# Index pages loaded one stage earlier on ScalarE's queue, four score buffers, and samples' sums inside the prompt's steps

## The edit

The page table and the pages of samples 0 to 5 are loaded in the projection: SyncE loads the table, ScalarE reads each page's number from it and issues the page's load, behind its last operation there. Each sample has a page buffer of its own; six lie in a part of the tile "keys" that the projection doesn't use, two in a part that it does, and these two samples' pages are still loaded by SyncE in the scoring stage. Rectified scores have four buffers instead of two. A sample's keys are turned every fourth step instead of every fifth, the samples' sum is made on VectorE behind step 40, and its transposition on TensorE behind step 44; the last copy stays behind the steps.

```diff
--- before.py
+++ after.py
@@ -2223,8 +2223,11 @@
     c = Carver(m.score[:])
     s.score = [c.take(score_width(i)) for i in range(TB)]
     c = Carver(m.resid[:])
-    s.rect = [c.take(1024) for _ in range(2)]
-    s.pages = [c.take(PAGES, IDIM) for _ in range(4)]
+    s.rect = [c.take(1024) for _ in range(4)]
+    at = 2 * N + KT * (IDIM + IH)
+    late = Carver(m.keys[:, :, 0:at])
+    early = Carver(m.keys[:, :, at:])
+    s.pages = [t.take(PAGES, IDIM) for t in (early,) * 6 + (late,) * 2]
     s.keys_t = [c.take(PAGES // 2, PAGE) for _ in range(4)]
     s.rel = c.take(B, PAGES, IH)
     s.ki_rows = c.take(TB, IDIM)
@@ -2277,6 +2280,8 @@
     units = QI_UNITS
     M = IDIM + IH
     place_in(m, 1)
+    s = l1_tiles(m)
+    last_page = m.ins["cache_kidx"].shape[0] - 1
     with nc.Block() as block:
 
         @block.gpsimd
@@ -2289,6 +2294,7 @@
 
         @block.sync
         def _(sp):
+            sp.dma_start(s.table, m.ins["page_table"].rearrange("(a b) j -> a (b j)", a=1)).then_inc(m.dma_b.sem, 16)
             sp.dma_start(m.last_raw, w_in[:, :, IN1_QI + units * P:IN1_QI + units * P + M]).then_inc(m.dma_a.sem, 16)
             for u in range(2, units):
                 load_unit(sp, m, u % 2, u // 2, w_in[:, :, IN1_QI + u * P:IN1_QI + u * P + P])
@@ -2312,6 +2318,12 @@
         @block.scalar
         def _(act):
             last_tile_act(act, m, m.g_mix[1])
+            act.wait_ge(m.dma_b.sem, m.dma_b.at(16))
+            for b in range(6):
+                for j in range(PAGES):
+                    page = act.value_load(s.table[0:1, b * PAGES + j:b * PAGES + j + 1], min_val=0, max_val=last_page)
+                    act.dma_start(s.pages[b][:, j], m.ins["cache_kidx"][bass.ds(page, 1)].rearrange("a p d -> p (a d)")
+                                  ).then_inc(m.page_in[b].sem, 16)
 
         @block.vector
         def _(dve):
@@ -2330,6 +2342,7 @@
     m.pool_a.passed(1)
     m.pe_a.passed(1)
     m.dma_a.passed(16)
+    m.dma_b.passed(16)
     m.x_stored.passed(16)
     norm_passed(m)
     units_passed(m, units)
@@ -2339,7 +2352,7 @@
 
     nc = m.nc
     m.left.close()
-    s = l1_tiles(m)
+    s = m.l1
     x = m.proj
     W = IDIM + IH
     half = TB // 2
@@ -2399,15 +2412,12 @@
 
         @block.sync
         def _(sp):
-            sp.dma_start(s.table, m.ins["page_table"].rearrange("(a b) j -> a (b j)", a=1)).then_inc(m.dma_a.sem, 16)
             sp.wait_ge(m.dve_a.sem, m.dve_a.at(1))
             sp.dma_start(m.outs["p_kidx"].rearrange("b (t p) d -> p (b t) d", p=P), s.ki_rows).then_inc(m.stored.sem, 16)
             sp.dma_start(m.outs["s_kidx"].rearrange("b a d -> (b a) d"), s.ki_smp).then_inc(m.stored.sem, 16)
-            sp.wait_ge(m.dma_a.sem, m.dma_a.at(16))
 
     m.pe_a.passed(3)
     m.dve_a.passed(1)
-    m.dma_a.passed(16)
 
 
 def phase_index(m):
@@ -2419,17 +2429,17 @@
     steps = [(i, h) for i in range(2, TB) for h in range(IH)]
     turned, logits = m.ps[6], m.ps[7]
     last_page = m.ins["cache_kidx"].shape[0] - 1
-    first, gap = 3, 5
+    first, gap = 3, 4
+    sum_at, turn_at = 40, 44
+    n_rect = len(rect)
     with nc.Block() as block:
 
         @block.sync
         def _(sp):
-            for b in range(B):
-                if b >= 4:
-                    sp.wait_ge(m.pe_c.sem, m.pe_c.at(b - 3))
+            for b in range(6, B):
                 for j in range(PAGES):
                     page = sp.value_load(s.table[0:1, b * PAGES + j:b * PAGES + j + 1], min_val=0, max_val=last_page)
-                    sp.dma_start(pages[b % 4][:, j], m.ins["cache_kidx"][bass.ds(page, 1)].rearrange("a p d -> p (a d)")
+                    sp.dma_start(pages[b][:, j], m.ins["cache_kidx"][bass.ds(page, 1)].rearrange("a p d -> p (a d)")
                                  ).then_inc(m.page_in[b].sem, 16)
 
         @block.tensor
@@ -2460,7 +2470,7 @@
                     pe.wait_ge(m.dve_d.sem, m.dve_d.at(b))
                 for j in range(PAGES // 2):
                     last = nc.tensor.transpose(turned[:, j * PAGE:(j + 1) * PAGE],
-                                               pages[b % 4][:, 2 * j:2 * j + 2].rearrange("p j d -> p (j d)"), m.ident[:])
+                                               pages[b][:, 2 * j:2 * j + 2].rearrange("p j d -> p (j d)"), m.ident[:])
                 last.then_inc(m.pe_c.sem, 1)
 
             def key_logits(b):
@@ -2479,20 +2489,21 @@
                     turn_keys((n - first) // gap)
                 if n >= first + 3 and (n - first - 3) % gap == 0 and (n - first - 3) // gap < B:
                     key_logits((n - first - 3) // gap)
-            pe.wait_ge(m.dve_e.sem, m.dve_e.at(1))
-            nc.tensor.transpose(turned[0:SB, 0:PAGE], s.tok_score.rearrange("p b j -> p (b j)"), m.ident[:]
-                                ).then_inc(m.pe_b.sem, 1)
+                if n == turn_at:
+                    pe.wait_ge(m.dve_e.sem, m.dve_e.at(1))
+                    nc.tensor.transpose(turned[0:SB, 0:PAGE], s.tok_score.rearrange("p b j -> p (b j)"), m.ident[:]
+                                        ).then_inc(m.pe_b.sem, 1)
 
         @block.scalar
         def _(act):
             for n, (i, h) in enumerate(steps):
                 act.wait_ge(m.pe_a.sem, m.pe_a.at(n + 1))
-                if n >= 2:
-                    act.wait_ge(m.dve_a.sem, m.dve_a.at(n - 1))
+                if n >= n_rect:
+                    act.wait_ge(m.dve_a.sem, m.dve_a.at(n - n_rect + 1))
                 w = score_width(i)
                 for c in range(0, w, 512):
                     e = min(w, c + 512)
-                    last = nc.scalar.activation(rect[n % 2][:, c:e], m.ps[2 * (n % 3) + c // 512][:, 0:e - c], ACT.Relu)
+                    last = nc.scalar.activation(rect[n % n_rect][:, c:e], m.ps[2 * (n % 3) + c // 512][:, 0:e - c], ACT.Relu)
                 last.then_inc(m.act_a.sem, 1)
 
         @block.vector
@@ -2530,28 +2541,31 @@
                     dve.wait_ge(m.pe_d.sem, m.pe_d.at(b - 3))
                 V.tensor_copy(keys_t[b % 4].rearrange("p j k -> p (j k)"), turned).then_inc(m.dve_d.sem, 1)
 
+            def token_scores():
+                dve.wait_ge(m.pe_d.sem, m.pe_d.at(B))
+                V.tensor_scalar(s.rel.rearrange("p b j h -> p (b j h)"), logits, 0.0, None, ALU.max)
+                V.drain()
+                V.tensor_tensor(s.rel, s.rel, s.w_all.unsqueeze(2).to_broadcast([P, B, PAGES, IH]), ALU.mult)
+                V.drain()
+                V.reduce_sum(s.tok_score.rearrange("p b j -> p (b j)"), s.rel.rearrange("p b j h -> p (b j) h"), AX_X
+                             ).then_inc(m.dve_e.sem, 1)
+
             for n, (i, h) in enumerate(steps):
                 dve.wait_ge(m.act_a.sem, m.act_a.at(n + 1))
                 V.drain()
                 w = score_width(i)
                 if h == 0:
-                    ins = V.tensor_scalar(s.score[i], rect[n % 2][:, 0:w], s.w_tok[:, i, h:h + 1], None, ALU.mult)
+                    ins = V.tensor_scalar(s.score[i], rect[n % n_rect][:, 0:w], s.w_tok[:, i, h:h + 1], None, ALU.mult)
                 else:
-                    ins = V.scalar_tensor_tensor(s.score[i], rect[n % 2][:, 0:w], s.w_tok[:, i, h:h + 1], s.score[i],
+                    ins = V.scalar_tensor_tensor(s.score[i], rect[n % n_rect][:, 0:w], s.w_tok[:, i, h:h + 1], s.score[i],
                                                  ALU.mult, ALU.add)
                 ins.then_inc(m.dve_a.sem, 1)
                 if n == 1:
                     weights_and_new()
                 if n >= first and (n - first) % gap == 0 and (n - first) // gap < B:
                     keep_keys((n - first) // gap)
-            dve.wait_ge(m.pe_d.sem, m.pe_d.at(B))
-            flat_rel = s.rel.rearrange("p b j h -> p (b j h)")
-            V.tensor_scalar(flat_rel, logits, 0.0, None, ALU.max)
-            V.drain()
-            V.tensor_tensor(s.rel, s.rel, s.w_all.unsqueeze(2).to_broadcast([P, B, PAGES, IH]), ALU.mult)
-            V.drain()
-            V.reduce_sum(s.tok_score.rearrange("p b j -> p (b j)"), s.rel.rearrange("p b j h -> p (b j) h"), AX_X
-                         ).then_inc(m.dve_e.sem, 1)
+                if n == sum_at:
+                    token_scores()
             dve.wait_ge(m.pe_b.sem, m.pe_b.at(2))
             V.tensor_copy(s.page_score[:, 0:PAGE], turned[0:SB, 0:PAGE])
```

## The program it belongs to

```python
q, k, v, qi, ki, wi = split_cols(rms_norm(x, norm_mix[1]) @ w_in1, IN1_SIZES)
ki_past = cache_kidx[page_table].reshape(db, past_len, IDX_DIM)      # samples only
logits = jnp.einsum('bqhd,bsd->bqhs', qi, ki_all) * (IDX_DIM ** -0.5)
score = jnp.einsum('bqhs,bqh->bqs', jax.nn.relu(logits), wi * (IDX_HEADS ** -0.5))
score = jnp.where(visible[None], score, -jnp.inf)
_, idx = lax.top_k(score, topk)
```

## The kernel as it stood

| | before |
|---|---|
| time, median of 3 (us) | 2848.54 (2847.07 to 2848.57) |
| time of the profiled execution (us) | 2846.56 |
| its span (us) | 2844.9 |
| TensorE busy, share of the span | 94% |
| VectorE, ScalarE, GpSimd busy | 39%, 20%, 42% |
| mean granted TensorE clock, of full speed | 0.94 |
| granted clock in each 4 us window from 1404 to 1436 us | 0.50 |
| VectorE's widest scoring step, 1024 columns, mean (us) | 1.28 |
| TensorE's waits for index pages (weight load's row) | 20.7 us in 7 waits |

### One profiled run, no edit

One profiled execution on the slowest core, in us unless ns is written; L12 is line 12 of the kernel. 1 busy time (PEld: TensorE's weight loads), 2 busy tenths in 40 slices (PEclk: granted clock), 3 DMA queues, 4 the chain that ended last, 5 costly groups with the idle time before them and its releaser, 6 DMA issues. The chain is left out here.

```text
span 2844.9 us, 43405 instructions
## 1 busy us (share of the span) xinstructions
PE 2686.9 (94%) x16469; PEld 2570.0 (90%) x16469; DVE 1100.2 (39%) x2395; ACT 563.5 (20%) x1011; POOL 1189.0 (42%) x1520
## 2 busy tenths in 40 slices
PE   7999789999999999999779988998999999999998
PEld 7999668999999999999648986878999999999998
DVE  6958356232121121224369884651332121121223
ACT  3010144111010010111045524540211010010112
POOL 5544203655455554565203301000555555465552
PEclk9999878999999999999789987995999999999998
DMA  6543534111111111113012213004211111111111
GB/s 199 104 86 89 155 87 144 57 45 45 45 51 45 44 47 49 44 44 108 22 40 85 90 58 107 1 4 139 88 38 52 44 45 50 47 44 44 47 49 67
DMA packets 291412, 188.45 MB, mean 66 GB/s; under 512 B 41030, under 2 KB 281290, under 8 KB 290522
## 3 DMA queue, kind: packets, MB, share of 16 engines
q1 hardware_dynamic: 266742, 175.65, 20.5%
q10 hardware_dynamic: 24548, 11.20, 2.7%
HBM read 151.84 MB, written 34.98 MB: 66 GB/s over the span
## 5 line engine op out<-in xcount | busy, mean ns | idle before, releaser
L403 POOL TENSOR_TENSOR w_hi<-w_raw,ones 128x256 fp32r<-128x256 f32 x720 | 619.4, 891 | 1357.8 <-PE ps L414 1228.4
L406 POOL TENSOR_TENSOR w_lo<-w_raw,w_hi 128x256 fp32r<-128x256 f32 x720 | 528.2, 764 | 25.6
L414 PE MATMUL ps<-next_hi,w_hi 128*128 128x344 f32 x1920 | 420.0, 328 | 13.6 <-PEq L1904 9.0
L414 PE MATMUL ps<-out_x_hi,w_hi 128*128 128x344 f32 x1920 | 409.3, 322 | 6.9 <-DVE out_x_lo L1941 6.9
L414 PE MATMUL ps<-next_lo,w_hi 128*128 128x344 f32 x1920 | 414.3, 325 | 0.0
L414 PE MATMUL ps<-next_hi,w_lo 128*128 128x344 f32 x1920 | 411.2, 323 | 0.0
L414 PE MATMUL ps<-out_x_lo,w_hi 128*128 128x344 f32 x1920 | 409.0, 321 | 0.0
L414 PE MATMUL ps<-out_x_hi,w_lo 128*128 128x344 f32 x1920 | 406.8, 320 | 0.0
L1966 DVE TENSOR_TENSOR resid<-ps,resid 128x344 f32 (+1 forms) x240 | 108.9, 509 | 707.3 <-PE ps L414 707.3
L414 PEld LDWEIGHTS ps<-next_hi,w_hi 128*128 128x128 f32 x1920 | 329.1, 192 | 15.3 <-issue 14.3
L414 PEld LDWEIGHTS ps<-next_lo,w_hi 128*128 128x128 f32 x1920 | 331.3, 192 | 0.0
(11 more groups left out here) (549 smaller groups left out, 2836.6 us busy)
## 6 DMA issues: line engine op xcount, KB each, us to landing
w_raw<-in_w_up SPq DMA_DIRECT2D x64, 512.0 KB, 4.0
w_raw<-in_w_down SPq DMA_DIRECT2D x64, 512.0 KB, 4.0
w_raw<-in_w_in SPq DMA_DIRECT2D x36, 512.0 KB, 4.2
resid_spill<-resid SPq DMA_DIRECT2D x2, 4128.0 KB, 13.4
ml_inputs<-in_ring SPq DMA_DIRECT2D x16, 516.0 KB, 3.0
resid<-resid_spill SPq DMA_DIRECT2D x4, 2064.0 KB, 7.6
w_raw<-in_w_out SPq DMA_DIRECT2D x16, 512.0 KB, 4.5
keys<-in_cache_k SPq DMA_DIRECT2D x64, 128.0 KB, 2.0
```

The source lines that it names most:

```text
L403: m.nc.gpsimd.tensor_tensor(parts(hi[:, k]), x[:, k], one, ALU.mult)
L406: last = m.nc.gpsimd.tensor_tensor(parts(lo[:, k]), x[:, k], hi[:, k], ALU.subtract)
L414: ins = nc.tensor.matmul(out[c], parts(w), parts(x[:, token_cols(c)]), start=first and n == 0, stop=last and n == 2)
```

## A guess before measuring

Page loads, then TensorE's own work at half clock, were taken to pace scoring. Scoring at 74 us instead of 92 gains 18, less 8 ahead, plus about 1 behind: 11 us faster, 2837.5 us, range 2829 to 2846.

## On the chip

The edit hardly moved the run time (-0.30%).

The kernel after takes 2839.97 us (median of 16 runs) against 2848.1 us for the kernel before in the same comparison: a ratio of 0.9970, 95% interval 0.9958 to 0.9983, or 8.5 us less by the ratio (5 to 12). The profiled execution after took 2839.06 us, its span is 2837.3 us, 7.6 us under the span before.

The account below looks back on a forecast made before the run.

Parts of the forecast that it names:

- The price ahead: Projection: ScalarE's 48 page issues take 50 us, end near 1394.5, and the next stage starts some 8 us later.
- The first 16 steps of scoring: Start of the scoring stage: with pages at hand, about 30 us, still at half clock, against 34.6 before.
- The next 32 steps: Rest of scoring's steps: about 43 us; VectorE's widest step 1.28 us, TensorE turning keys every fourth step up to step 31.
- The tail: End of scoring, behind the last step: 1 us, as the sums are made before.
- Behind scoring: Start of the stage behind scoring: about 1 us gained from TensorE at a higher clock.
- The sum: Whole kernel: 18 us less from scoring, 8 lost ahead, about 1 more gained behind: 11 us faster.
- The way to slower: Scoring: longer idle ahead leaves TensorE at half clock; stage keeps 92 us, time about 2857 us; slower 0.07.

## Looking back

### Why the time was forecast about right, with two terms that were not

**What made the kernel faster.** Pages at hand. With the rest of the change kept and all pages loaded by SyncE in the scoring stage, the kernel took 2855.86 us, 1.0029 times the kernel before (1.0019 to 1.0039); with the pages of six samples loaded a stage ahead it is 0.9970 times. The early pages are so worth (1.0029 - 0.9970) x 2848 = 17 us here, price included, and every other part of the change together is no gain without them.

**The price ahead: right in its cause, a little small.** The prediction was that ScalarE's 48 issues of 1.04 us outlast the projection and push the next stage back by 8 us (its own terms, 1345.1 + 48 x 1.04, give an end at 1395.0 and not at 1394.5, so 8.4 us). They took 50.6 us, ended 9.3 us behind VectorE's last work there, and the projection grew by 9.4 us. With 32 pages instead of 48 ScalarE was done at 1379.9, ahead of the others, and the projection took 63.0 us again, against 62.3 before the change and 71.7 after; in the timed runs that kernel's ratio is 0.9951 (0.9935 to 0.9968) against the change's 0.9970 (0.9958 to 0.9983), 5 us with overlapping intervals. The Trainium skill, "DMA: Bandwidth & Descriptors", section "Issuing engines are not separate DMA queues", says that starting transfers on several engines saves only the time on the sequencer that starts them. The trace agrees: a page cost ScalarE 50.62/48 = 1.05 us and SyncE 69.88/64 = 1.09 us before, so the change moved that time to an engine that could spend 41 of the 50 us while others were still at work.

**The first 16 steps of scoring: near in this execution.** Forecast at 30 us at half clock, measured 31.4 (34.6 before). With the page waits gone TensorE was busy for 24.6 of the first 25 us, all at a granted clock of 0.50. In the other traces with early pages, where the clock rose after 10 to 25 us, these steps took 22.9 to 31.4 us, so the close match is in part luck.

**The next 32 steps: the step that failed.** They were put at 43 us, on the silent assumption of a full clock and of VectorE keeping up beside TensorE. They took 48.0 (1438.5 to 1486.5). Most of the miss, 3.3 to 3.9 of the 5 us, goes with the key turns at every fourth step. They crowd TensorE's work into the first 34 steps, where it is busy without a gap and granted 0.83, 0.83 and 0.66 in the three stretches of 5 us from 1432, and leave VectorE's work for the end, where TensorE has 12.6 of 15 us to do. From step 16 to the end of the stage the kernel after took 48.8 us, and so did a kernel with the early pages and every fourth step, but two score buffers and the sums behind the steps. With every fifth step it was 45.0 us (else as in the change, the sum moved back by three steps for it) and 45.5 (the early pages alone: two score buffers, every fifth step, the sum behind the steps).

In the timed runs the kernel took 2827.54 us with every fifth step and all else as in the change (0.9943, 0.9924 to 0.9963), 2830.95 us with the early pages alone (0.9936, 0.9923 to 0.9949), and 2839.1 us with the early pages and every fourth step (0.9980, 0.9966 to 0.9993). So the change as made gives back some 8 to 13 of the 18 us that its early pages gain, through one number: 12.5 us between the last two ratios, whose intervals lie apart, and 7.7 between the change's and that with every fifth step, whose intervals overlap a little. Scoring took 80.3 us with the change and 68.8 with every fifth step. Of these 11.5 us 3.9 lie behind the first 16 steps and 7.6 in them, where the clock rose after 25 us in the one trace and after 15 in the other. With each trace's loss to the clock taken out, an estimate, the order of the work alone costs 4 to 5 us: 64.1, 64.1 and 65.3 us in the three traces with early pages and every fourth step, 60.3 in both with every fifth. That the denser order causes the lower clock is not shown, since a traced execution with every fourth step and two buffers had the clock up after 10 us and a scoring of 71.8 us.

**The tail: right, but no gain.** Put at 1 us, it is 0.9 us from the last copy to the selection's first instruction. The sums' work on VectorE only went into the steps: with every fourth step the time from step 16 to the end of the stage is 48.8 us with the sums inside or behind them.

**Behind scoring: too small, and it made up for the miss.** The prediction gave 1 us to a higher clock where the stage behind begins. The selection, whose code is the same, took 214.5 us instead of 220.2, at a mean granted clock of 0.91 instead of 0.88. The gain isn't at its beginning but in the stretch around its last 48 key loads, and went with the clock. The windows of the kernel before, and then of the kernel after (stretch, length, busy times, granted clock, DMA share, GB/s):

```profile
1600.00:1705.00 105.00, 96.89 (x596) 93.43 (x594) 81.66 (x211) 35.05 (x79) 14.38 (x21) 0.81 0.23 67
```

```profile
1599.50:1699.00 99.50, 93.14 (x596) 89.70 (x594) 81.02 (x210) 34.89 (x78) 14.40 (x21) 0.86 0.25 71
```

The same 596 matmul records and nearly the same busy time on VectorE, 5.5 us less. A second trace of the kernel before had 218.9 us for the selection, and the kernel with four early samples 214.4, so this is not simply one lucky trace; but the kernels with every fifth step instead, or without early pages, had 217.9 and 218.2. In all eight traces the stage's length goes with its mean granted clock: 217.5 to 220.2 us at 0.88 or 0.89, 214.4 and 214.5 at 0.91. The cause of the higher clock stays open.

**The sum.** Forecast were 11 us: 18 from scoring, less 8, plus 1. The traces show 11.8 from scoring, less 9.4, plus 5.7 in the selection, plus 1.4 in the rest, less 2.0 that the work ahead of all this took longer in this execution: 7.6 us, and 8.5 in the timed runs. The time came near the forecast because a gain in scoring that was put 6 us too high met one in the selection that was put 5 us too low, and that is luck.

**The way to slower** that was feared, half clock through most of scoring with the stage still at 92 us, did not come: the clock was at half for 25 us, against 40 in the first trace of the kernel before and 33 in the second, and reduced for 15 more, and the stage was 11.8 us shorter.

### What to carry to other kernels

Loads moved ahead to an idle engine are free only until that engine becomes the last of its stage: count its issues at the measured time of one, and move no more than fit (32 here, not 48). When a wait is taken away, ask what sets the pace next before packing work closer; here TensorE did, and side work at every fifth step, spread to the end of the loop, beat every fourth step by 8 to 13 us. Parts that came in together should be timed apart: here the four score buffers and the sums inside the steps showed no gain together, and the spacing of the key turns a loss.

### What the runs showed of the hardware

TensorE's granted clock did not follow its busy time alone. In the kernel after, TensorE was busy in 24.6 us of the first 25 us of scoring and was granted 1.2 GHz throughout, and between 1442 and 1447 us it was busy in all 5 us and granted 0.66, where with every fifth step it had 1.00 at 9.3 of 10 us busy. The rise came 25 us into the stage in this trace, after 25 and about 15 in two with every fifth step, and after 10 in one with every fourth and two buffers. Executions of one kernel differ with the clock: the 16 of the kernel after lie between 2830.05 us, at a mean granted clock of 0.945, and 2848.67 us at 0.939. The Trainium skill, "TensorE: Matmul & The Clock Gate", section "What's actually happening", says that a monitor sets the clock by how busy the engine has been. The idle stretch ahead of scoring bears that out (in the kernel after the clock was 1.00 from 1385 to 1388 us and 0.50 from 1397 to 1407), the busy half-clock stretch does not as the profile counts busy time, and the measurement decides.
